# Delta rule in a diffusion block: turning block-diagonal inverses on VectorE in 32x32 squares instead of on TensorE

## What was changed

The first five turns of a step and direction (t2, and those after levels 0 to 3, blocks of 2 to 32) are made by VectorE. One instruction transposes each square of 32x32 of the 128x512 buffer on the spot. For a matrix whose blocks are at most 32 wide and aligned this is the whole transpose. It reads U and writes T in SBUF. TensorE's transposes and ScalarE's copies for these turns are gone; the turn after level 4 stays as it was. TensorE waits on a new semaphore, `turned`, before Y. VectorE transposes directly behind its own add, after waiting for it, and it takes t2 after a wait for GpSimd's first U.

```diff
+BLOCK_TURNS = 5
@@ dn_order
-                if level < 5:
+                if level == BLOCK_TURNS - 1:
                     both("T", i, level)
@@ plan of PSUM banks
-            elif stage == "t2":
-                plan(key, b + 1)
@@ TensorE, dn_stage
-                elif stage == "t2":
-                    pe.wait_ge(u0_ready[d], i + 1)
-                    heads(("t2", i, d), of(U[:, par, d]), None, transpose=True)
                 elif stage == "Y":
                     pe.wait_ge(nlm_ready[d], 6 * i + level + 1)
-                    banks.await_read(pe, ("t2", i, d) if level == 0 else ("T", i, d, level - 1))
+                    if level < BLOCK_TURNS:
+                        pe.wait_ge(turned[d], BLOCK_TURNS * i + level + 1)
+                    else:
+                        banks.await_read(pe, ("T", i, d, level - 1))
                     heads(("Y", i, d, level), of(nlm[:, d, level]), of(T[:, d]))
@@ ScalarE, dn_stage
-                elif stage in ("t2", "Y", "T", "V"):
+                elif stage in ("Y", "T", "V"):
                     key = (stage, i, d) + ((level,) if stage in "YT" else ())
                     b = banks.await_full(act, key)
-                    dst = {"t2": T, "T": T, "Y": Y, "V": Vn}[stage]
+                    dst = {"T": T, "Y": Y, "V": Vn}[stage]
@@ VectorE, dn_stage
+                elif stage == "t2":
+                    dve.wait_ge(u0_ready[d], i + 1)
+                    dve.transpose(T[:, d], U[:, par, d]).then_inc(turned[d], 1)
                 elif stage == "U":
                     key = ("U", i, d, level)
                     b = banks.await_full(dve, key)
                     banks.release(dve.tensor_tensor(U[:, par, d], U[:, par, d], ps[:, b, :], ALU.add), key)
+                    if level < BLOCK_TURNS - 1:
+
+                        banks.await_read(dve, key)
+                        dve.transpose(T[:, d], U[:, par, d]).then_inc(turned[d], 1)
```

More of the change, by code:

```diff
@@ L371, in hybrid_block_kernel @@
         two = lambda name: [sem(name + x) for x in ("_fwd", "_bwd")]
-        rows_in, gm_ready, et_ready, lt_done, u0_ready, nlm_ready, r_ready, o_used = (
-            two(x) for x in ("rows_in", "gm_ready", "et_ready", "lt_done", "u0_ready", "nlm_ready", "r_ready", "o_used"))
+        rows_in, gm_ready, et_ready, lt_done, u0_ready, nlm_ready, r_ready, o_used, turned = (
+            two(x) for x in ("rows_in", "gm_ready", "et_ready", "lt_done", "u0_ready", "nlm_ready", "r_ready", "o_used", "turned"))
         ka_set = sem("ka_set")
```

## The program it belongs to

```python
def gated_delta_chunked(q, k, v, g, beta, s0):
    gc = jnp.cumsum(g, axis=-1)
    decay = jnp.exp(jnp.where(incl, gc[..., :, None] - gc[..., None, :], -jnp.inf))
    kb = k * beta[..., None]
    lmat = jnp.where(strict, jnp.einsum('bhnid,bhnjd->bhnij', kb, k) * decay, 0.0)
    a = lmat + jnp.eye(CHUNK)
    u = triangular_solve(a, v * beta[..., None], lower=True, unit_diagonal=True)
    w = triangular_solve(a, kb * jnp.exp(gc)[..., None], lower=True, unit_diagonal=True)
    intra = jnp.einsum('bhnid,bhnjd->bhnij', q, k) * decay
    ...
    def step(S, xs):
        v_new = u_i - w_i @ S
        o_i = qd_i @ S + intra_i @ v_new
        S = S * gl_i + kd_i.T @ v_new
```

## The kernel as it stood

| | |
|---|---|
| three runs | 2307.08, 2307.8 (median), 2314.47 us |
| span of the profiled execution | 2312.5 us |
| TensorE busy | 2140.7 us (93%), 9364 matmul instructions |
| VectorE, ScalarE, GpSimd busy | 810.7, 639.1, 427.9 us |
| delta stage | about 443 to 919 us |
| TensorE clock | granted in full for nearly all of the stage |

### Profiler output for the unedited kernel

How to read it: one execution, slowest core, us unless ns; L and a number is a source line. 1 busy time by engine, 2 the same in 40 slices (tenths; PEclk the granted TensorE clock), 3 DMA queues, 4 the chain that set the end, 5 groups by cost and what they waited for, 6 DMA issues and landing times. The chain is left out here.

```text
span 2312.5 us, 25589 instructions
## 1 busy us (share of the span) xinstructions
PE 2140.7 (93%) x9364; PEld 1314.3 (57%) x9364; DVE 810.7 (35%) x1287; ACT 639.1 (28%) x1271; POOL 427.9 (19%) x361
## 2 busy tenths in 40 slices
PE   7999999989899999899999999769999999999991
PEld 3554444688888888375665765434444444444440
DVE  1840678533444444633333125521111111111115
ACT  2411333244344343433333322211111111111113
POOL 0430010456645563200000000000000000000002
PEclk9989999999999999899999989879999999999995
DMA  9520101321000000001000041337888888888866
GB/s 358 221 64 2 36 23 59 111 73 37 20 19 20 20 19 29 1 1 37 1 1 1 1 188 64 134 121 272 355 320 332 345 321 350 326 322 356 319 246 236
DMA packets 75764, 332.85 MB, mean 144 GB/s; under 512 B 6992, under 2 KB 36000, under 8 KB 62624
## 3 DMA queue, kind: packets, MB, share of 16 engines
q1 hardware_dynamic: 63728, 288.14, 32.4%
q0 software_dynamic: 7200, 26.22, 3.2%
q10 hardware_dynamic: 4752, 17.30, 1.8%
HBM read 297.49 MB, written 34.16 MB: 143 GB/s over the span
## 5 line engine op out<-in xcount | busy, mean ns | idle before, releaser
L815 PE MATMUL ps<-arena 128*128 128x128 f32 x3568 | 429.8, 280 | 48.3 <-DVE arena L1615 15.8
L815 PEld LDWEIGHTS ps<-arena 128*128 128x128 f32 x3568 | 409.7, 185 | 68.5 <-issue 29.1
L1055 PE MATMUL ps<-arena 128*128 (+1 forms) x528 | 234.9, 596 | 3.0 <-ACT arena L1267 3.0
L1073 PE MATMUL ps<-arena 128*128 x528 | 232.3, 592 | 1.3 <-ACT arena L1281 1.3
L1061 PE MATMUL ps<-arena 128*128 (+1 forms) x528 | 232.4, 591 | 0.0
L1161 ACT ACTIVATE arena<-ps 128x512 f32<-128x512 f32 x260 | 152.7, 600 | 234.1 <-PE ps L815 234.1
L877 PE MATMUL ps<-arena 128*128 128x512 f32 (+1 forms) x512 | 194.2, 538 | 0.0
L1875 DVE TENSOR_TENSOR arena<-arena,ps 128x512 f32<-128x512 f32 x33 | 22.7, 688 | 448.0 <-PE ps L1061 448.0
L1445 POOL COPY arena<-arena 128x1 int32 (+1 forms) x34 | 6.2, 181 | 905.9 <-PE ps L1045 638.4
L1061 PEld LDWEIGHTS ps<-arena 128*128 128x128 f32 x528 | 99.7, 189 | 127.3 <-issue 127.3
L1055 PEld LDWEIGHTS ps<-arena 128*128 128x128 f32 x528 | 98.6, 192 | 116.3 <-issue 114.3
(11 more groups left out here) (284 smaller groups left out, 2077.5 us busy)
## 6 DMA issues: line engine op xcount, KB each, us to landing
arena<-in_w_exp_gate SPq DMA_DIRECT2D x33, 2048.0 KB, 12.2
arena<-in_w_exp_up SPq DMA_DIRECT2D x33, 2048.0 KB, 16.4
arena<-in_w_exp_down SPq DMA_DIRECT2D x33, 2048.0 KB, 8.8
yb_dram<-arena ACTq DMA_DIRECT2D x33, 512.0 KB, 11.1
arena<-in_w_ada SPq DMA_DIRECT2D x4, 4096.0 KB, 17.9
arena<-gate_rows SPq DMA_DIRECT2D x20, 512.0 KB, 3.7
arena<-in_w_ada SPq DMA_DIRECT2D x4, 2048.0 KB, 16.2
arena<-in_x SPq DMA_DIRECT2D x16, 512.0 KB, 3.8
```

What stands on the lines that cost most here:

```text
L815: ins = pe.transpose(out, lhsT(h), ident) if transpose else pe.matmul(out, lhsT(h), rhs(h), start=True, stop=True)
L1055: ins = pe.matmul(ps[:, 2, :], xT[:, k, :], weights(n, 0, k), start=(k == 0), stop=(k == KT - 1))
L1073: ins = pe.matmul(ps[:, 5 + half, :], hidT[:, j, :], weights(n + 1, DOWN_AT, 2 * j + half), start=(j == 0), stop=(j == FT - 1))
```

## A guess before measuring

TensorE was taken to set the delta stage's pace, with stalls for readers. Gains of 26.6 + 8.0 + 0.9 + 0 = 35 us off the 2307.8 median gave 2273 us, range 2260 to 2300.

## On the chip

Change in run time: -1.8%.

The changed kernel takes 2267.89 us (median; 2265.44 to 2273.04), the kernel before in the same session 2307.89. The ratio is 0.9823, 95% interval 0.9804 to 0.9842: 40 us faster, where 35 were forecast.

A forecast was written before the change was run, and what follows sets the result against it.

The forecast's parts named there:

- The price: Length of one VectorE transpose of 512 columns, in no profile row; taken as 0.70 us from the nearest add.
- The two ends that were left open: Rivals on transpose length: 1.23 us, giving 2318, chance 0.09; blocked beside GpSimd's masks, up to 0.96 more, 2290, chance 0.12.
- two cycles a column: Rival on VectorE's transposes: 1.23 us each makes the kernel 10 us slower, 2318 us; chance 0.09.
- The replay by level: One full delta step followed engine by engine: Y0f to Y0f falls from 48.1 to 43.7 us, gaining 4.4.
- the prediction's table: Reader starts of products Y and updates U by level and direction (f, b); gain grows from 0.6 to 4.4 us.
- the first subtraction: Direction f's two-SBUF-input VectorE operation in level 0, beside GpSimd's masks; its 1.65 us was assumed unchanged.
- Levels 2 and 3, which have other matmuls to hide behind, give back: In a full step these levels return TensorE's 0.87 us of turns and a stall of some 0.5; levels 0 and 1 little.
- The stall of some 0.5 us behind the turns: TensorE's wait behind the removed turns in levels 2 and 3, claimed to be given back besides 0.87 us of turns.
- Step 0: Start of the delta stage: t2 waits for VectorE's last convolution, 4 to 5 us lost, later given back; net 0.
- The other steps: Delta steps 3 to 8 give 26.6 us together, steps 1 and 2 3.9 and 4.1, step 9 0.9.
- The clock: Rival: more level 0 waits halve TensorE's clock each step, costing 8 x 1.5 = 12 us, 2285; chance 0.08.
- Nothing behind the stage: Claim that attention after the delta stage has no start of its own, so the stage's 35 us reaches the end.

The follow-up runs named there:

- the pair with R from PSUM: R minus (K S) beta e^gc made by four operations reading PSUM and one SBUF stream, in both the changed kernel and the one before: 2252.52 and 2286.27 us.
- late turns alone: Against the kernel before, VectorE makes only the turns behind levels 2 and 3; TensorE and ScalarE keep the others: 2280.35 us, ratio 0.9867.
- TensorE's time put back: Changed kernel plus unread TensorE transposes of a constant at t2 and behind the updates of levels 0 to 3, without ScalarE's copies: 2287.43 us, ratio 0.9901.
- R from PSUM: Changed kernel with multiply and two-SBUF-input subtraction replaced by four operations taking one stream from PSUM and R from SBUF: 2252.52 us, ratio 0.9751.
- early turns only: Against the kernel before, VectorE makes only t2 and the turns behind levels 0 and 1; TensorE and ScalarE keep the others: 2296.42 us, ratio 0.9934.
- adds first: Changed kernel with VectorE's order at levels 0 to 3 altered: both directions' adds, then both transposes: 2287.11 us, ratio 0.9906.
- transposes twice: Changed kernel with every VectorE transpose made twice, one behind the other with a wait: 2355.24 us, ratio 1.0204.
- first t2 on TensorE: Changed kernel with only the very first t2, in step 0, made by TensorE with ScalarE's copy: 2266.97 us, ratio 0.9804.

## Looking back

### Why the prediction was right

*The price.* 0.70 was taken, 0.71 measured, at all 80 places behind an add. The two ends that were left open are closed: it is not the 1.23 us of two cycles a column, and neither the transposes nor GpSimd's masks beside them are longer (0.71 and 1.27 us). The estimate from the Trainium skill, "VectorE: DVE Perf Modes", The three transpose paths, was 0.71, and the trace agrees. It follows from the 311 ns there and 384 more columns at the 1.04 ns of the earlier trace rows, still an estimate; a fixed part of 150 cycles would have given 0.69. The prediction's argument that every fp32 row of VectorE takes one cycle a column or less does not hold even for the earlier trace rows, whose four operations of 1284 columns take 2.47 us each beside GpSimd; it did no harm, since the transpose does not wait for GpSimd.

*The replay by level.* For Y0f to Y0f 43.7 us were forecast, 4.4 less than before; measured 43.0 and 5.1. At the marks of the prediction's table, by the starts of the groups on TensorE in step 4, the gain so far in us is:

| mark | forecast | after against before | the pair with R from PSUM |
|---|---|---|---|
| Y1b | 0.6 | 1.2 | 0.6 |
| U2f | 0.7 | 1.4 | 0.8 |
| Y3b | 2.1 | 2.8 | 2.2 |
| Y4b | 3.5 | 4.2 | 3.6 |
| U5b | 3.6 | 4.2 | 3.6 |
| next Y0f | 4.4 | 5.1 | 4.5 |

So levels 2 and 3 and t2 gave what was forecast (1.4, 1.4 and 0.9 for 0.8), and the surplus stands at the first mark, in level 0. The term that was mis-sized is the first subtraction: I had carried both over at 1.65 us. GpSimd's masks now start 3.3 us ahead of the next Y0f (654.35 and 657.62) instead of 6.3, and the first subtraction finds GpSimd nearer to the end of an operation. (The forecast's own times had 3.1 us ahead, but no consequence was drawn from it.) It starts at 618.29, GpSimd's mask ends at 618.77, and it is done 0.55 us later; the second starts at 620.55, and GpSimd's end is 621.67, again 0.55 before its own. The pair with R from PSUM shows it: 4.5 without the subtraction, 5.1 with it, and the forecast at every mark. The Trainium skill, "SBUF — State Buffer", Terms, has the pair of ports held for the full instruction; the trace agrees with that as a wait for the rest of GpSimd's instruction, not a slower rate: 1.03 and 1.67 us for the same operation.

*The split of TensorE's time.* "Levels 2 and 3, which have other matmuls to hide behind, give back": right, by the late turns alone (31 of 40 us) and by TensorE's time put back (0.88 and 0.87 us a step there, 0 at t2, and in levels 0 and 1 the 0.5 of the subtraction). The stall of some 0.5 us behind the turns was right too: that much stays gained in level 2 and in level 3 with TensorE's time put back.

*Step 0* was right: Y1f there is 5.0 us later than before (462.1 for 457.1), with the granted clock at 0.66 from 455.5 to 462.1, and Y0 of step 1 is level with before (489.9 for 490.0). *The other steps* in the profiles: steps 1 and 2 gave 8.3 us for 8.0, steps 3 to 8 30.1 for 26.6, and step 9 1.8 for 0.9 up to its last level. The sum of 35 thus came out at 40, most of the surplus in the steps with both subtractions beside the masks.

*The clock* was given 0.08 as a rival of its own. It came in part: the stage of the change has three stretches at half clock in steps 1 to 3 and one in step 6, where before had two. Steps 3 and 6 are 43.83 us for 43.01, so each costs 0.8, and those in steps 1 and 2 1.1 (level 1 at 7.83 and 7.91 for the 6.70 of R from PSUM); the rival had 1.5. In kernels with longer waits in level 0 (early turns only, adds first, transposes twice) most steps have one. Their times missed the expectations, each on the slow side, by 5, 10 and 25 us; the stretches account for much of it, as the level table shows, but not provably for all.

*Nothing behind the stage* took the gain up: Y0f of step 9 is 38.5 us earlier, the whole span 41.3.

### What to carry to other kernels

Work moved off a busy engine gives that engine's time back where it has other work queued at that moment (1.8 of the 5.1 us a step here); where it waits, only a shorter way to the end of the wait counts (most of the rest). Read for each wait of the schedule what stands behind it, and put the sum together level by level. A second operation on the engine that releases the wait costs twice where nothing covers it, since the other stream's operation queues behind it (1.5 us a level for 0.71 more in each direction), so its place in the queue counts beside its length (1.2 us a step). An operation of VectorE with two SBUF inputs beside GpSimd has no fixed length: it changes with the phase of the schedule, so a form with one of them in PSUM is worth more beside GpSimd than its length alone says.

### What the runs showed of the hardware

A 128x512 fp32 transpose in 32x32 squares takes VectorE 0.711 to 0.716 us behind an add (0.666 to 0.703 at t2), the same beside GpSimd's work, 0.02 more than an add of that size from PSUM. A subtraction with two SBUF inputs and a GpSimd mask hold each other up: 1.03 to 1.67 us for 0.69, and 1.71 for 1.26. TensorE's granted clock fell to 0.50, 1.2 GHz, for 3.4 us at a time in a stage that is 90% busy. Before such a stretch TensorE had been busy 0.40 us of 2.50 in step 2 of the change, 0.72 of 2.50 in step 3, and 1.30 of 3.00 in the kernel before.

```profile
536.00:538.50 2.50, 0.40 (x3) 0.43 (x4) 2.46 (x4) 0.00 (x0) 2.50 (x3) 0.99 0.00 0
538.50:541.90 3.40, 3.40 (x18) 3.40 (x17) 0.79 (x2) 0.94 (x2) 3.40 (x4) 0.50 0.00 0
...
576.90:579.40 2.50, 0.72 (x7) 0.56 (x6) 2.50 (x3) 0.00 (x0) 2.50 (x2) 1.00 0.00 0
579.40:582.80 3.40, 3.40 (x17) 3.27 (x17) 2.31 (x4) 0.11 (x1) 3.40 (x4) 0.50 0.03 5
620.70:623.20 2.50, 0.73 (x7) 0.56 (x6) 2.50 (x3) 0.00 (x0) 2.50 (x2) 1.00 0.00 0
623.20:626.60 3.40, 2.95 (x24) 2.63 (x24) 2.31 (x4) 0.60 (x1) 3.40 (x4) 1.00 0.00 0
```

The last two rows are step 4 of the same run at the same place: the same 0.73 us of 2.50 busy, and no fall. So the waits ahead of a stretch do not decide it alone.

Runs of one kernel also differ in their mean granted clock, and their times with it, by up to 14 us (first t2 on TensorE: 2260.5 us at 0.963, 2274.1 at 0.956). Why a stretch comes in one step or run and not in the next is open.
